# Oldest-opened banks and a gate in two paths: a fused fp32 two-block kernel on one core

**Profile.** The page is one execution under the profiler, slowest core; times in us unless marked ns, Lnnn a source line. Parts: engine busy times, 40 slices in busy tenths (PEclk is TensorE's granted clock), DMA queues, the critical chain, the costliest instruction groups (busy, mean ns, idle before and its releaser), DMA issues.

```text
span 1442.7 us, 21213 instructions
## 1 busy us (share of the span) xinstructions
PE 1402.9 (97%) x8232; PEld 1139.3 (79%) x8232; DVE 889.0 (62%) x1589; ACT 759.6 (53%) x1258; POOL 153.0 (11%) x199
## 2 busy tenths in 40 slices
PE   7999999999999999999999999999999989989998
PEld 6887777799887788777789978787777558777776
DVE  4555667766554455666857666577554655678665
ACT  5545785455444444578346554434556422543873
POOL 6042000000000000000000000000312450132210
PEclk9999999999999999999999999999999999999999
DMA  8874337696655755333889655553223001354110
GB/s 284 262 163 139 118 117 262 187 285 201 204 176 174 278 188 175 117 118 120 267 243 238 200 177 175 172 150 88 60 84 107 22 0 59 100 172 117 60 31 30
DMA packets 183843, 220.70 MB, mean 153 GB/s; under 512 B 6811, under 2 KB 103637, under 8 KB 183744
## 3 DMA queue, kind: packets, MB, share of 16 engines
q1 hardware_dynamic: 179376, 211.65, 47.2%
q0 software_dynamic: 3328, 7.69, 2.6%
q10 hardware_dynamic: 1040, 0.00, 0.0%
HBM read 216.31 MB, written 3.01 MB: 152 GB/s over the span
## 4 chain that ended last, share of the span: by engine, by line
PE 84%; DVE 9%; ACT 3%; issue 2%; DMA 1%; POOL 1%; SPq 0%; DVEq 0%; ACTq 0%
PE bank L640 23%; PE bank L642 22%; PE bank L641 22%; DVE w_low L1905 2%; PE bank L1156 2%; PE bank L727 1%; PE bank L1119 1%; PE bank L1132 1%; PE bank L657 1%; DVE arena L2318 1%; DMA raw<-in_w_up 1%; PE bank L1291 1%; PE bank L791 1%; ACT w_high L1434 1%; PE bank L877 1%
## 5 line engine op out<-in xcount | busy, mean ns | idle before, releaser
L1905 DVE TENSOR_TENSOR w_low<-raw,w_high 128x1024 fp32r<-128x1024 f32 x344 | 414.2, 1215 | 280.9 <-ACT w_high L1434 278.0
L1434 ACT ACTIVATE w_high<-raw 128x1024 fp32r<-128x1024 f32 x352 | 365.4, 1047 | 323.0 <-PE bank L642 253.8
L640 PE MATMUL bank<-w_high,acts_r 128*128 128x512 f32 (+1 forms) x848 | 339.6, 401 | 6.3 <-DVE w_low L1905 6.1
L642 PE MATMUL bank<-w_high,acts_r 128*128 128x512 f32 (+1 forms) x848 | 330.6, 390 | 0.0
L641 PE MATMUL bank<-w_low,acts_r 128*128 128x512 f32 (+1 forms) x848 | 330.3, 390 | 0.0
L640 PE MATMUL bank<-acts_r,w_high 128*128 128x256 f32 (+1 forms) x736 | 228.1, 310 | 1.7 <-DVE arena L2377 1.3
L642 PE MATMUL bank<-acts_r,w_low 128*128 128x256 f32 (+1 forms) x736 | 224.1, 304 | 0.0
L641 PE MATMUL bank<-acts_r,w_high 128*128 128x256 f32 (+1 forms) x736 | 223.6, 304 | 0.0
L640 PEld LDWEIGHTS bank<-w_high,acts_r 128*128 128x128 f32 x848 | 160.0, 189 | 51.2 <-issue 9.6
L642 PEld LDWEIGHTS bank<-w_high,acts_r 128*128 128x128 f32 x848 | 160.1, 189 | 36.8
L641 PEld LDWEIGHTS bank<-w_low,acts_r 128*128 128x128 f32 x848 | 160.4, 189 | 32.8 <-issue 0.2
(11 more groups left out here) (324 smaller groups left out, 1663.3 us busy)
## 6 DMA issues: line engine op xcount, KB each, us to landing
raw<-in_w_in SPq DMA_DIRECT2D x69, 1024.0 KB, 5.2
raw<-in_w_up SPq DMA_DIRECT2D x64, 512.0 KB, 6.9
raw<-in_w_down SPq DMA_DIRECT2D x32, 1024.0 KB, 5.0
raw<-in_w_ada SPq DMA_DIRECT2D x24, 1024.0 KB, 7.6
raw<-in_w_in SPq DMA_DIRECT2D x34, 512.0 KB, 5.1
raw<-in_w_o SPq DMA_DIRECT2D x8, 1024.0 KB, 8.2
raw<-in_w_out SPq DMA_DIRECT2D x8, 1024.0 KB, 5.1
raw<-in_w_out_c SPq DMA_DIRECT2D x4, 768.0 KB, 5.4
```

Of the source, the lines that this page charges most:

```text
L640: mm(o, lh, rh, start=start, stop=False)
L642: return mm(o, ll, rh, start=False, stop=stop)
L1434: run(A_(high, src, ACT.Copy), (high_ready, n + 1))
L1905: run(V.tensor_tensor(low, src, high.bitcast(F32), ALU.subtract), split_done(n))
```

**Starting point.**

| | us |
|---|---|
| median of 3 executions | 1443.36 |
| lowest, highest | 1442.81, 1444.52 |
| the profiled execution | 1444.52 |
| its span, first to last instruction | 1442.7 |
| mean granted TensorE clock | 0.994 of full speed |
| TensorE matmul busy | 1402.9 (97%) |
| TensorE weight load busy | 1139.3 (79%) |
| VectorE busy | 889.0 (62%) |
| ScalarE busy | 759.6 (53%) |
| GpSimd busy | 153.0 (11%) |

**Reference program.**

```python
proj = rmsnorm(x, norm_mix) @ w_in              # 1024 -> 3*1536 + 3*1024
q, k, v = heads(proj[..., :3 * MIX_WIDTH])      # 24 heads of 64
gates = sigmoid(proj[..., 3 * MIX_WIDTH:])      # [S, 3, 1024], one gate per branch
o_a = dilated_mixture(q[a], k[a], v[a])         # 12 heads, softmax in three dilation groups
o_b = moba_attention(q[b], k[b], v[b])          # 6 heads, plain causal softmax at 256 tokens
o_c = stick_breaking_attention(q[c], k[c], v[c])  # 6 heads
merged = gates[0] * (o_a @ w_out_a) + gates[1] * (o_b @ w_out_b) + gates[2] * (o_c @ w_out_c)
x = x + merged @ w_o
x = x + square(relu(rmsnorm(x, norm_mlp) @ w_up)) @ w_down
```

**Change tried.**

**What it does.** (1) `open_bank` takes the bank that was opened longest ago, whenever its last group was closed. (2) The sigmoid of the gates is split in another way. ScalarE first takes the absolute value of the scaled gate from the bank into a scratch of two rows (`gate_log`, in a place of the arena that was left free), in `gate_size`. Then VectorE, which waits for that, takes min(x, 0) from the bank and empties it (`gate_floor`). A round later ScalarE forms ln(1 + exp(-abs x)) in the scratch, VectorE subtracts it (`gate_exponents`, a new step), and ScalarE takes one exponential of the difference. `gate_size` waits for the subtraction two gates back, since the scratch has two rows. (3) On ScalarE the exponents of a unit stand behind the copies of the second product for every kind, and `take_heads_high` of rounds 6 and 9 stands ahead of the gate step and the roundings it calls. (4) On VectorE the low parts of weights that are due in a round stand ahead of `gate_floor` and `stick_sums`. (5) `needed` and `most` are gone; for the merged rows VectorE forms all low parts that are due before both its subtractions. The lines of the functions in the middle move by 4 to 7 numbers.

```diff
@@ -65,7 +65,6 @@
 ROUND = 1.5 * 2.0 ** 23
-LOWEST_GATE = -87.33
 PI_IN = float(np.nextafter(np.float32(math.pi), np.float32(0)))
@@ -315,7 +314,7 @@
         assert qT_at + 2 * MIX // P * SEQ <= qkv_at + 2 * FF // P * SEQ
-        at[0] += D
+        gate_log = carve(at, 2, 512)
@@ -500,7 +499,10 @@
         gates_of = [(l, n) for l in range(LAYERS) for n in range(6 * TILES)]
+        gate_sized = Signal(sem("gate_sized"), gates_of)
+        gate_logged = Signal(sem("gate_logged"), gates_of)
         gates_ready = Signal(sem("gates_ready"), gates_of)
+        gate_exponent = Signal(sem("gate_exponent"), gates_of)
         up_ready = Signal(sem("up_ready"), [(l, m) for l in range(LAYERS) for m in range(16)])
@@ -515,7 +517,7 @@
         uses = [0] * BANKS
-        closed = [-1] * BANKS
+        opened = [-1] * BANKS
         HALVES = half_list()
@@ -527,10 +529,6 @@
-        def gate_rows_of(key):
-            _, _, c, t = key
-            return gates[:, t, (c - 9) // 2, (c - 9) % 2 * 512:((c - 9) % 2 + 1) * 512]
-
         def bank(*key):
@@ -578,14 +576,9 @@
-            def due(self, *key, ahead=0, most=math.inf):
-                p, end = position[key] + ahead, self.n + most
-                while self.n < min(end, len(quarters)) and (self.n < SPLITS or position[self.n - SPLITS] <= p):
-                    self.next()
-
-            def needed(self, *key):
-
-                while self.n < len(quarters) and position.get(self.n, math.inf) <= position[key]:
+            def due(self, *key, ahead=0):
+                p = position[key] + ahead
+                while self.n < len(quarters) and (self.n < SPLITS or position[self.n - SPLITS] <= p):
                     self.next()
@@ -603,18 +596,18 @@
-                b = min(among, key=lambda x: closed[x])
+                b = min(among, key=lambda x: opened[x])
                 number[key] = (b, uses[b])
                 if uses[b]:
                     pe.wait_ge(bank_emptied[b], uses[b])
                 uses[b] += 1
-                closed[b] = math.inf
+                opened[b] = max(opened) + 1
                 return banks[b]
             def close_bank(ins, *key):
                 ins.then_inc(filled(*key)[0], 1)
                 counts["order"] += 1
-                position[key] = closed[number[key][0]] = counts["order"]
+                position[key] = counts["order"]
@@ -1554,55 +1547,58 @@
+                def gate_size(key):
+
+                    _, _, c, t = key
+                    n = len(sized)
+                    sized.append(gates[:, t, (c - 9) // 2, (c - 9) % 2 * 512:((c - 9) % 2 + 1) * 512])
+                    splits.due(*key)
+                    if n >= 2:
+                        act.wait_ge(*gate_exponent.at(l, n - 2))
+                    act.wait_ge(*filled(*key))
+                    run(A_(gate_log[:, n % 2, :], bank(*key)[:, :], ACT.Abs, scale=nstat[:, 2, t:t + 1]), gate_sized.by(l, n))
+
                 def gate_log_steps():
                     new = range(len(logged), len(sized))
                     logged.extend(new)
-                    for n in new:
-                        key, g = sized[n]
-                        act.wait_ge(*emptied(*key))
-                        run(A_(g, g, ACT.Exp, scale=-1.0))
                     run.settle()
                     for n in new:
-                        g = sized[n][1]
-                        run(A_(g, g, ACT.Ln, bias=eps_col[:, 1:2]))
-
-                def gate_exp_steps():
-
+                        run(A_(gate_log[:, n % 2, :], gate_log[:, n % 2, :], ACT.Exp, scale=-1.0))
                     run.settle()
-                    while len(done) < len(logged):
-                        n = len(done)
-                        done.append(n)
-                        g = sized[n][1]
-                        run(A_(g, g, ACT.Exp, scale=-1.0), gates_ready.by(l, n))
+                    for n in new:
+                        run(A_(gate_log[:, n % 2, :], gate_log[:, n % 2, :], ACT.Ln, bias=eps_col[:, 1:2]), gate_logged.by(l, n))
+
+                def gate_exp_step():
+
+                    n = len(done)
+                    done.append(n)
+                    act.wait_ge(*gate_exponent.at(l, n))
+                    run(A_(sized[n], sized[n], ACT.Exp), gates_ready.by(l, n))
                 for i in range(len(U) + 1):
-                    sticks_now = i == len(U) or U[i][0] == "C"
                     if i >= 2:
                         take_sums(i - 2)
                         splits.due("o", l, i - 2)
-                    if not sticks_now:
-                        exponents_of(i)
                     if i:
                         take_second(i - 1)
-                    if not sticks_now:
-                        splits.due("s", l, i, 1)
                     gate_log_steps()
-                    if sticks_now and i < len(U):
+                    if i < len(U):
                         exponents_of(i)
                         splits.due("s", l, i, 1)
-                    gate_exp_steps()
+                    while len(done) < len(logged):
+                        gate_exp_step()
+                    if i in (6, 9):
+                        take_heads_high((6, 9).index(i))
                     if i == len(U):
                         splits.due("o", l, i - 1)
                         take_sums(i - 1)
                         take_heads_high(2)
                     for key in ended_in[(l, i)]:
-                        splits.due(*key)
-                        sized.append((key, gate_rows_of(key)))
-                    if i in (6, 9):
-                        take_heads_high((6, 9).index(i))
+                        gate_size(key)
                 gate_log_steps()
-                gate_exp_steps()
+                while len(done) < len(logged):
+                    gate_exp_step()
                 for b in range(4):
@@ -2146,13 +2142,25 @@
+                floored, exponents = [], []
+
                 def gate_floor(key):
-                    t = key[3]
-                    splits.needed(*key)
-                    dve.wait_ge(*filled(*key))
-                    run(V.tensor_scalar(gate_rows_of(key), bank(*key)[:, :], nstat[:, 2, t:t + 1], LOWEST_GATE, ALU.mult, ALU.max),
-                        emptied(*key))
+                    _, _, c, t = key
+                    n = len(floored)
+                    floored.append(gates[:, t, (c - 9) // 2, (c - 9) % 2 * 512:((c - 9) % 2 + 1) * 512])
+                    splits.due(*key)
+                    dve.wait_ge(*gate_sized.at(l, n))
+                    run(V.tensor_scalar(floored[n], bank(*key)[:, :], nstat[:, 2, t:t + 1], 0.0, ALU.mult, ALU.min), emptied(*key))
+
+                def gate_exponents():
+
+                    run.settle()
+                    while len(exponents) < len(floored):
+                        n = len(exponents)
+                        exponents.append(n)
+                        dve.wait_ge(*gate_logged.at(l, n))
+                        run(V.tensor_tensor(floored[n], floored[n], gate_log[:, n % 2, :], ALU.subtract), gate_exponent.by(l, n))
@@ -2167,6 +2175,9 @@
                         take_heads_low((7, 10).index(i))
+                    gate_exponents()
+                    if i < len(U):
+                        splits.due("s", l, i, 1)
                     if i == len(U):
@@ -2174,21 +2185,15 @@
                         stick_sums(i)
-                        splits.due("s", l, i, 1)
-                    for key in ended_in[(l, i)]:
-                        splits.due(*key)
                     if l == 0 and i == 3:
                         condition()
+                gate_exponents()
                 take_ada()
                 def take_merged(c):
                     for b in range(2 * c, 2 * c + 2):
-                        if c:
-                            splits.needed("mT", l, b)
-                            splits.due("mT", l, b, most=3 - b)
-                        else:
-                            splits.due("mT", l, b)
+                        splits.due("mT", l, b)
                         dve.wait_ge(*high_done["mT", l, b])
```

**Effect.** Run time went up by 1.6%.

| | before | after |
|---|---|---|
| median, us (4 executions each) | 1443.09 | 1466.35 |
| lowest, highest | 1442.46, 1444.52 | 1465.61, 1467.47 |
| ratio | | 1.0158, 95% interval 1.0146 to 1.0171 |
| the profiled execution, us | 1444.52 | 1464.02 |
| span | 1442.7 | 1462.2 |

The changed kernel is slower by 23.3 us, 1.6%. The forecast was 1463, its own range 1455 to 1470.

The account below looks back on a forecast made before the run. TensorE was taken to bound block 1's attention stages, so only its new waits and clock falls cost: 9.8 us in layer 0 plus 10.1 in layer 1, 19.9 on the 1443.36 median, giving 1463 us (+1.4%), range 1455 to 1470.

Parts of the forecast that it names:

- What bounds the kernel: Block 1's attention stages: TensorE sets the time, other engines cost only when it waits; stages about 8 us longer each.
- The banks: Start of attention: TensorE waits for ScalarE's copies to empty the reused bank, 1.5 us in layer 0, 2.4 in layer 1.
- The order in the rounds: Gate bank waits on a later floor: 1.0 us in round 1, 0.3 in round 7, 4.0 in round 9.
- The added work is hidden: Attention stages: 24 Abs and 24 subtractions, 8.2 us per layer on each engine, fit in their spare time.
- The term for the merges: End of the attention stage: last gates ready later, costing 0.7 us in layer 0 and 0.5 in layer 1.
- The merged rows: Second half of merged rows: three low parts ahead of VectorE's subtractions make TensorE wait 0.8 us per layer.
- The -0.4 for the wait at 758.44: Layer 1: weight slots freed earlier may remove a later TensorE wait of 0.43 us on a low part.
- The sum: Both layers of block 1: 9.8 plus 10.1, together 19.9 us, added to the median.
- Rival A: Whole change: slack covers every floor, time not slower, 1443 us (1442 to 1445); 5%.
- B: Only banks and merge end cost, in-order chains of rounds 1 to 9 being shorter: 6.3 us, 1450 us; 12%.
- C: Waits chain through rounds 3, 5 and 7, with a second fall of the clock: 28 us, 1471 us; 18%.
- D: As forecast but without the clock's fall after round 9's wait: 1460 us; 65% together with the forecast.

Follow-up runs that it names:

- bank_opened: The kernel before with only the new choice of banks (opened longest ago): 1447.95 us, ratio 1.0029.
- bank_closed: The changed kernel with the old choice of banks (closed longest ago): 1460.45 us, ratio 1.0124.
- lows_first: The kernel before with only VectorE's new order, low parts of weights ahead of the floor and stick sums: 1454.12 us, ratio 1.0079.
- heads_back: The changed kernel with ScalarE's copy of the finished heads back behind the absolute values in rounds 6 and 9: 1462.99 us, ratio 1.0137.
- exps_back: The changed kernel with ScalarE's exponents and roundings of A and B units back ahead of the second product's copies: 1461.80 us, ratio 1.0133.
- work_only: The kernel before plus only the added gate operations, floor not waiting for the absolute value, which is taken from SBUF; old banks, orders, merge end: 1447.85 us, ratio 1.0033.
- uncoupled: The changed kernel with the floor needing only TensorE and ahead of low parts, absolute value from SBUF, minimum in the subtraction: 1455.02 us, ratio 1.0082.
- abs_first: The changed kernel with absolute value, floor and stick sums ahead of the roundings and low parts due with them: 1466.23 us, ratio 1.0166.
- after_again: The changed kernel run once more, unaltered, for a second trace: 1465.77 us.
- merged_all: The kernel before with only the new merged-rows step, three low parts ahead of the second half's two subtractions: 1444.10 us, ratio 1.0005.
- mended: The changed kernel's gate arithmetic, still from the bank, with old banks, exponents, heads, merge end, and floor ahead of low parts: 1452.13 us, ratio 1.0065.

**Why the prediction held, point by point.**

**What bounds the kernel.** Right. TensorE's busy time in the stages left no room, and each wait that the change put inside the stages went through to the end of block 1. The stages were forecast about 8 us longer each; they grew by 9.1 and 11.6 us in the first trace and 9.3 and 11.1 in the second. Most of the excess lies in layer 1: the longer start wait and a fall of the clock behind it in the first trace, a double one in round 9 in the second.

**The banks.** Waits of 1.5 and 2.4 were forecast, 1.63 and 2.50 measured; bank_opened and bank_closed price this part at 4.9 and 5.9 us with the falls of some executions. The step that missed is that I gave no fall of the clock to the wait of 2.4 us. I counted falls by length, from one wait of 3.61 us. Of seven traces with this same wait of 2.50 us, four have the fall (1.6 us) and three don't.

**The order in the rounds.** 1.0, 0.3 and 4.0 us forecast; 1.21, 0.27 and 3.92 measured, in each layer, and none in rounds 3 and 5. lows_first, heads_back and exps_back bear out the sum's parts: in round 9 the low part and the copy of the heads, with the absolute value hidden beside the low part; in round 1 the exponents' place, together with the low parts ahead of the floor (lows_first alone has no wait there). Round 1's working is off by 0.2 as written: 139.6 less 138.8 is 0.8, and the sum takes 1.0. TensorE stood at this product at 138.93 in the kernel before; the measured wait of 1.21 us puts the floor at about 140.1 in that count, 0.5 us later than the 139.6 added up.

**The added work is hidden.** Right inside the stages and wrong in general: work_only shows 4.5 us of waits behind them when the work is added in the uncoupled form. The term for the merges (0.7 and 0.5) was of about the right size in layer 0 (0.9 us) and wrong in layer 1, where the distance shrinks by 0.2 us at the merges in both traces of the changed kernel. Since this wait differs between the two traces of the kernel before as well (0.29 and 0.67 us in layer 1), terms of this size can't be told from one trace.

**The merged rows.** 0.8 forecast, 0.80 measured. The -0.4 for the wait at 758.44 seems to come true (the distance shrinks by 0.3 and 0.4 us there), but that is luck: the wait is absent in the second trace of the kernel before too, so it varies between executions of the same kernel and is not shown to depend on the earlier slots.

**The sum.** 19.9 forecast for block 1, 22.7 and 21.7 in the two traces, 23.3 between the medians. The shortfall in the traces is the unforecast fall at the scores (1.6, first trace alone), the double length of the last one (1.0, second trace alone), and 0.1 to 0.3 us too little for each wait at the start and in rounds 1 and 7, less what was counted too much at the merges of layer 1. Over the whole program the two traces are 19.5 and 21.3 us longer than the first trace of the kernel before; the 2 to 4 us between that and the 23.3 of the medians are differences between executions, 2.1 of them in the first trace by the pace told in the last section. Rival A falls with the waits, B with round 9. C (chained waits in rounds 3 and 5) did not come. D (no fall) is refuted by both traces: all 12 waits of 2.98 us or more in the stages have the fall with them.

**What to carry to other kernels.**

Where one engine is full and the others have slack, a step that an engine does for the full one is late by everything that stands ahead of it in its own queue, whether or not that work is needed soon: price an edit of the order from the timelines of the round with the least reserve, and expect the prices to add. A step on engine B that waits for engine A turns A's queue into B's queue; in the two orders tried here, moving it forward in B only chose who was late, the bank or what stands behind. Reuse the bank that was closed first, not the one opened first, where groups are held open for different lengths of time.

**What the runs showed of the hardware that I had not expected.**

**The fall of the clock isn't told by the wait.** The wait of 2.50 us had it in four traces of seven, once with and once without in the same kernel; the wait of 2.41 us in abs_first had it in layer 1 and not in layer 0; waits of 1.8 us and less in block 1 never had it. A fall costs 1.5 to 1.7 us by the distance behind the wait. In round 9 of layer 1 it was twice as long in three of the four traces with the wait of 3.92 us (after_again, bank_closed, exps_back), but did not cost twice as much: there it began while TensorE still waited, and that part costs nothing. By the distance it cost 2.4 to 2.6 us. In exps_back TensorE goes on at 680.41, and the next 5 us have a clock of 0.51 (0.49 x 5 = 2.4 us):

```profile
680.41:685.41 5.00, 5.00 (x14) 4.15 (x15) 1.87 (x4) 0.33 (x1) 0.00 (x0) 0.51 0.00 0
```

The Trainium skill (TensorE: Matmul & The Clock Gate, "Part 1: The HAM clock gate") says of the slow matmuls at a kernel's start that their number is "run-variable"; these traces show the same of a wait in the middle.

**One stretch of products has two speeds.** In layer 1 the up projection (256 columns, weight loads back to back) ran at 5.65 us for a group of 48 matmuls in some traces and at 5.44 in others. TensorE in a stretch of 25 us there, in the kernel before, then in the changed kernel's first and second trace (columns as in the earlier trace rows):

```profile
790.00:815.00 25.00, 25.00 (x214) 25.00 (x214) 17.30 (x19) 14.04 (x17) 0.00 (x0) 1.00 0.61 179
```

```profile
811.00:836.00 25.00, 25.00 (x223) 25.00 (x222) 17.52 (x19) 14.22 (x18) 0.00 (x0) 1.00 0.65 184
```

```profile
811.00:836.00 25.00, 25.00 (x214) 25.00 (x214) 17.25 (x20) 14.58 (x18) 0.00 (x0) 1.00 0.65 187
```

214 matmuls, 223 and 214 in the same time, at full clock and 25.00 us busy each. lows_first, uncoupled, merged_all and mended had the faster pace too, the other nine traces not, and in layer 0 none had it. It is worth 2.1 us of an execution and belongs to none of the kernels: the changed kernel shows both. I can't say what sets it; one such trace beside one without would have given a false part of the result.
